# Pair products in one block, pair keys by transpositions, and fewer or cheaper sums on TensorE in a hybrid decoder layer

## Chip, cores and metric

One Trainium2 chip, all 8 cores, one program on each. The metric is device time in microseconds of the slowest core. Time before: 450.66 us, the median of 3 runs (450.3 to 522.9).

## What is computed

One layer of a causal decoder over 1024 rows of 1024 features, all in float32. What matters here:

```python
xn = rms_norm(h, attn_norm_w)
z = xn @ w_in                  # q | k | v of 3 groups | conv value | conv gate | memory q | gates
q = rms_norm(q per head, q_norm_w); k = rms_norm(k per head, k_norm_w)
# group g: causal attention with window and stride (128,1), (512,4), (2048,16), T5 bias
attn = sum over groups of softmax(lse) * dilated_window_attention(q, k, v)
u = causal_depthwise_conv(zc_val * sigmoid(zc_gate), 31 taps)
u = silu(layer_norm(u))        # mean and variance over 512 channels
M = cross attention of memory q (rms_norm per head) into 256 memory rows
h = h + (sig(g_A)*(attn@W_a) + sig(g_C)*(u@W_c) + sig(g_M)*(M@W_m)) @ w_out
h = h + (silu(gt) * a) @ w_down          # a, gt = conv3(rms_norm(h) @ w_up)
```

## The kernel before

Each core owns 128 rows of the output and 2 rows before them (ROWS = 130), for the last convolution. It computes the keys and values that these rows need itself, so cores do not talk. The work is a list of 62 steps (`plan`, line 144), and every engine goes through it in the same order, one step after the other:

- Token steps (k and v): 128 tokens against 512 columns of weights. Activations and weights are split into a high and a low part in the type F32R, and three products of 512 columns replace one in F32 (`three`, line 890, lines 891 to 893), 24 products a step. Eight steps make the keys of group 2, five those of group 1, two those of group 0, two those of the memory; two and two make values.
- Feature steps (q, gates, branches, out, up): 128 x 128 blocks of weights against 130 columns in plain F32 (`features_pe`, line 1149, product at line 1173). Each F32 product is two passes on TensorE, and appears as two records in the trace.
- Steps for scores, softmax, transpositions, mixing of values (lines 1529 and 1570), layer norm sums, and the feed-forward part, whose down projection is in split form.

Weights come in units of 512 KB (two blocks of 128 x 512) into a ring of 9 buffers called raw, and later into further places that have become free (`give_homes`, line 303). SyncE issues the loads in one fixed order; each waits until the buffer's former content is used (`entry_freed`, line 659), and loads behind it in the queue wait with it. For token steps ScalarE makes the high part (line 732) and VectorE the low part (line 743).

The parts that the change touches:

- Pair products. Two rows of keys or values lie ahead of the tiles of groups 1 and 0 (twice keys, once values). They are made in the step marked "pair" of a group by products of the 32-column form: the stationary side is `pairs` (32 columns, 2 used), the moving side the raw weights, 512 columns, and four such products run side by side in the four column groups of the array (`pair_pe`, line 807, product at line 816). The four column groups hold partial sums over different blocks of weights. A visit of four products stands behind the second unit of the step and one behind the fourth. ScalarE copies the result to k_pair or v_pair (line 826).
- Pair keys. In the next step TensorE sums the four partial sums and turns them with one product for each head: k_pair is stationary, and `chosen` (128 x 2, from the identity) moves (`kp_pe_sum`, line 828, product at line 834). VectorE copies the 8 columns (line 844), squares them; a product with ones (line 852), a power on GpSimd and a scaling follow.
- q's norm. After a q step ScalarE squares 520 columns from PSUM (line 1219); TensorE sums over partitions with a stationary matrix of ones, two products of 260 columns in F32 (`q_pe_sums`, line 1221, product at line 1225), in a token step behind the second unit, in a feature step behind the first. ScalarE takes the root (line 1233), VectorE inverts (line 1238) and scales (line 1244), and GpSimd spreads q to the layouts of the scores.
- Layer norm. `conv_sum` holds 4 planes of 128 channels x 130 rows. `ln_sum_pe` (line 1611, product at line 1615) adds all four with ones as stationary, VectorE centres (line 1629), ScalarE squares (line 1634), `ln_var_pe` (line 1619, product at line 1623) adds the squares, ScalarE takes the root and VectorE inverts and scales; SiLU on ScalarE (line 1651) writes bact_conv, which the conv branch step reads.

Of the kernel before, what the change touches and what calls it, by code (L numbers as in the profile page):

```python
# [8 lines left out]
F32 = mybir.dt.float32  # L9
F32R = mybir.dt.float32r  # L10
# [82 lines left out]
LN_TOTAL, LN_CENTRED, LN_SQUARED, LN_VAR_TOTAL, LN_ROOTED, LN_INVERTED, LN_NORMED, LN_SILU = range(1, 9)  # L93
# [209 lines left out]
def give_homes(steps, ring):  # L303
# [6 lines left out]
    for e in ring:  # L310
# [33 lines left out]
def build_program(nc):  # L344
# [63 lines left out]
    with ExitStack() as ctx:  # L408
# [5 lines left out]
        def at(name, offset, shape, dt=F32):  # L414
# [61 lines left out]
        q_rstd = at("q_rstd", TEMP_AT + 4096 + ROW4, [2, 2 * ROWS])  # L476
        p_t = at("p_t", TEMP_AT, [TILES, NH, PXW])
# [10 lines left out]
        vecs = at("vecs", o + 1024, [NV])  # L488
        o += 1024 + padded(NV * 4)
# [12 lines left out]
                 ("kp_raw", [NH * HALO]), ("kp_sq", [NH * HALO]), ("kp_ms", [NH * HALO]), ("kp_rstd", [NH * HALO]),  # L502
                 ("chosen", [HALO])]
        (minus_half, k_sum, k_ms, k_rstd, ss_x, ss_mem, eps_x, eps_mem, rstd_x, rstd_mem, ss_class, rstd_class, neg_max, sums_l,
         recip_l, eps, root_table, pair_ss, pair_ms, pair_rstd, kp_raw, kp_sq, kp_ms, kp_rstd, chosen) = (
# [63 lines left out]
        def sem(name):  # L569
# [16 lines left out]
        pair_used, pair_copied, chosen_set, kp_summed, kp_taken, kp_squared, kp_totalled, kp_meaned, kp_rstd_done, kp_done = (  # L586
            sem(n) for n in ("pair_used", "pair_copied", "chosen_set", "kp_summed", "kp_taken", "kp_squared", "kp_totalled",
# [6 lines left out]
        q_squared, q_summed, q_rooted, q_inverted, q_done, q_spread = (  # L594
            sem(n) for n in ("q_squared", "q_summed", "q_rooted", "q_inverted", "q_done", "q_spread"))
# [211 lines left out]
        def pair_pe(pe, st, half):  # L807
            which, bank = (1 if st.g == 1 else 0), st.n_pair % 2
            if half == 0:
                wait_banks(pe, bank)  # L810
                pe.wait_ge(pairs_done, 1)
            for j in range(4):
                k = 4 * half + j
                e = st.units[k // UNIT_K]
                wait_entry(pe, e)
                mm = nc.tensor.matmul(psum[32 * j:32 * j + 32, bank, :], pairs[:, which, k], raw_of(e)[:, k % UNIT_K],  # L816
# [1447 lines left out]
```

## Time and profile before

| | |
|---|---|
| median of 3 runs | 450.66 us |
| the profiled execution | 451.05 us |
| its span (slowest core, core 3) | 449.2 us |
| spans of the 8 cores | 446.1 to 449.2 us |
| busy: PE, PEld | 440.6 us (98%), 399.4 us (89%) |
| busy: VectorE, ScalarE, GpSimd | 236.0, 188.7, 60.4 us |
| granted TensorE clock, core 3 | 0.996 on the mean |
| moved by DMA | 106.61 MB, 237 GB/s |

PE is TensorE's products, PEld its loads of the stationary side, which overlap them; DVE is VectorE, ACT ScalarE, POOL GpSimd, SP SyncE. A record of a pass lasts longer than the distance to the next, since passes overlap in the array; what a group of passes costs is read from starts. In a timeline a row merges successive records of one kind, and its second number is the time from the first start to the last end. "issue" is idle time for which the profile shows no releaser.

### The profile page before, as it was taken

To read this page: it belongs to the slowest core of one execution; us is meant where nothing else is said; L and a number is where in the kernel's file an instruction comes from. 1 tells how busy PE (TensorE), PEld (TensorE's weight loads), DVE (VectorE), ACT (ScalarE), POOL (GpSimd) and SP (SyncE) were. 2 spreads that over 40 slices of the span, in tenths; PEclk is the share of its full clock that TensorE was granted. 3 is DMA by queue.
4 is the path that set the end of the run, shared out by engine and by line. 5 is a ranking of instruction groups with operands and counts; after the bars stand their busy time and mean duration, and the time that the engine had idled before them with its cause. 6 is when DMAs were issued, how large, how long until landed. Compare 5 with 4: busy or idle time off the path is not lost.

```text
span 449.2 us, 7873 instructions; the slowest of 8 cores (446.1 to 449.2 us)
## 1 busy us (share of the span) xinstructions
PE 440.6 (98%) x3148; PEld 399.4 (89%) x3148; DVE 236.0 (53%) x502; ACT 188.7 (42%) x348; POOL 60.4 (13%) x92
## 2 busy tenths in 40 slices
PE   7999999999999999999999999999999999999996
PEld 6777866899969878999999989989999999999995
DVE  1724383414733799288983701252237755555443
ACT  3674782224412573487113111582015644444341
POOL 1066531622214400000000002000000000000000
PEclk9899999999999999999999999999999999999999
DMA  7999935618068499645899994967999999995001
GB/s 200 320 330 266 294 103 152 201 31 323 0 188 307 126 323 331 224 146 188 266 319 325 332 322 152 324 212 269 327 330 336 343 317 328 347 341 202 1 2 47
DMA packets 32768, 106.61 MB, mean 237 GB/s; under 512 B 5547, under 2 KB 6971, under 8 KB 32699
## 3 DMA queue, kind: packets, MB, share of 16 engines
q1 hardware_dynamic: 31580, 101.92, 69.5%
q10 hardware_dynamic: 1152, 4.19, 3.0%
q8 instruction: 25, 0.41, 0.4%
q14 instruction: 11, 0.09, 0.1%
HBM read 105.53 MB, written 0.55 MB: 236 GB/s over the span
## 4 chain that ended last, share of the span: by engine, by line
PE 90%; DVE 3%; ACT 2%; DMA 2%; POOL 1%; issue 1%; SPq 0%; POOLq 0%
PE psum L1173 45%; PE psum L891 9%; PE psum L893 8%; PE psum L892 8%; PE psum L1529 5%; PE psum L1570 3%; DMA raw<-w_units 2%; PE psum L1113 1%; PE psum L816 1%; PE psum L955 1%; PE psum L971 1%; PE psum L1225 1%; PE psum L975 1%; DVE wlo L743 1%; POOL k_rstd L1089 1%
## 5 line engine op out<-in xcount | busy, mean ns | idle before, releaser
L1173 PE MATMUL psum<-own,raw 128*128 128x130 f32 (+1 forms) x768 | 92.4, 279 | 0.0
L1173 PEld LDWEIGHTS psum<-own,raw 128*128 128x128 f32 x768 | 90.4, 191 | 0.6 <-issue 0.4
L1173 PEld LDWEIGHTS psum<-hn,raw 128*128 128x128 f32 x640 | 72.8, 191 | 1.3 <-issue 0.7
L1173 PE MATMUL psum<-hn,raw 128*128 128x130 f32 x640 | 73.0, 275 | 0.5 <-DVE hn L1807 0.5
L891 PE MATMUL psum<-wlo,x_hi 128*128 128x512 f32 x120 | 49.7, 414 | 0.0
L893 PE MATMUL psum<-whi,x_lo 128*128 128x512 f32 x120 | 47.0, 392 | 0.0
L892 PE MATMUL psum<-whi,x_hi 128*128 128x512 f32 x120 | 46.8, 390 | 0.0
L1843 DVE SCALAR_TENSOR_TENSOR conv_up<-psum,vecs,conv_up 128x128 f32<-128x128 f32 x88 | 24.8, 345 | 36.8 <-ACT conv_up L1832 36.5
L743 DVE SCALAR_TENSOR_TENSOR wlo<-raw,norm_w,whi 128x512 fp32r<-128x512 f32 x48 | 33.5, 747 | 10.6 <-ACT whi L732 10.6
L732 ACT ACTIVATE whi<-raw,norm_w 128x512 fp32r<-128x512 f32 x48 | 31.2, 719 | 3.5 <-DMA raw<-w_units 3.1
L1609 DVE SCALAR_TENSOR_TENSOR conv_sum<-u,vecs,conv_sum 128x130 f32<-128x130 f32 x120 | 32.3, 349 | 0.0
L1074 ACT ACTIVATE k_sq<-psum 128x512 f32<-128x512 f32 x17 | 10.1, 596 | 50.5 <-PE psum L893 46.5
L891 PEld LDWEIGHTS psum<-wlo,x_hi 128*128 128x128 f32 x120 | 22.6, 188 | 7.7 <-issue 2.9
L1832 ACT ACTIVATE conv_up<-psum,vecs 128x128 f32<-128x128 f32 x44 | 16.5, 455 | 27.3 <-PE psum L1173 24.2
L1080 DVE TENSOR_REDUCE k_sum<-k_sq 128x4 f32<-128x512 f32 x17 | 11.5, 678 | 30.6 <-ACT k_sq L1074 30.6
L893 PEld LDWEIGHTS psum<-whi,x_lo 128*128 128x128 f32 x120 | 22.5, 188 | 5.0
L892 PEld LDWEIGHTS psum<-whi,x_hi 128*128 128x128 f32 x120 | 22.6, 188 | 4.0
L739 DVE TENSOR_TENSOR wlo<-raw,whi 128x1024 fp32r<-128x1024 f32 x22 | 25.9, 1219 | 0.0
L1238 DVE RECIPROCAL q_rstd<-q_rstd 128x260 f32<-128x260 f32 x8 | 14.2, 1773 | 21.5 <-ACT q_rstd L1233 21.5
L1095 DVE TENSOR_TENSOR k_normed<-psum,k_rstd 128x512 f32<-128x512 f32 x17 | 11.7, 691 | 23.1 <-POOL k_rstd L1089 23.1
L726 ACT CAST whi<-raw 128x1024 fp32r<-128x1024 f32 x22 | 22.8, 1049 | 2.5 <-PE psum L893 2.5
L1529 PE MATMUL psum<-p_t,x_class 128*128 128x204 f32 x128 | 22.4, 337 | 0.0
(258 smaller groups left out, 672.9 us busy)
## 6 DMA issues: line engine op xcount, KB each, us to landing
raw<-w_units SPq DMA_DIRECT2D x166, 512.0 KB, 9.0
raw<-x_tiles SPq DMA_DIRECT2D x8, 512.0 KB, 13.2
raw<-x_rows SPq DMA_DIRECT2D x8, 512.0 KB, 13.9
x_class<-x_classes ACTq DMA_DIRECT2D x8, 512.0 KB, 9.4
s_att<-bias_lines SPq DMA_DIRECT2D x24, 64.0 KB
raw<-mem_rows SPq DMA_DIRECT2D x2, 512.0 KB, 8.2
raw<-mem_tiles SPq DMA_DIRECT2D x2, 512.0 KB, 3.7
own<-x_own SPq DMA_DIRECT2D x1, 640.0 KB, 16.0
```

The source lines that it names most:

```text
L726: nc.scalar.copy(whi[:, e.m % SPLIT], raw_of(e)).then_inc(w_hi, 1)
L732: hi = nc.scalar.activation(whi[:, e.m % SPLIT, kk], raw_of(e)[:, kk], ACT.Copy, scale=norm_w[:, c:c + 1])
L739: nc.vector.tensor_tensor(lo, src, hi, ALU.subtract).then_inc(w_lo, 1)
L743: part = nc.vector.scalar_tensor_tensor(lo[:, kk], src[:, kk], norm_w[:, c:c + 1], hi[:, kk], ALU.mult, ALU.subtract)
L891: nc.tensor.matmul(dst, lhs[0], rhs[1], start=first, stop=False, skip_group_check=True)
L892: nc.tensor.matmul(dst, lhs[0], rhs[0], start=False, stop=False, skip_group_check=True)
L893: return nc.tensor.matmul(dst, lhs[1], rhs[0], start=False, stop=last, skip_group_check=True)
L1173: mm = nc.tensor.matmul(block(st.pair, f, 0, st.rows, st.rows), raw_of(e)[:, kk, f * P:(f + 1) * P], rhs[:, k, 0:st.rows], start=k == 0 an ...
L1529: mm = nc.tensor.matmul(heads[:, :, f * SEG:f * SEG + PXW], x_class[:, n, k * P:(k + 1) * P], p_t[:, n].rearrange("p h s -> p (h s)"), sta ...
L1609: nc.vector.scalar_tensor_tensor(conv_sum[:, f], src, weight, conv_sum[:, f], ALU.mult, ALU.add).then_inc(conv_done, 1)
L1832: b = nc.scalar.activation(conv_up[:, st.c % FFN_BUFS, f], block(st.pair, f, 0, OWN), ACT.Identity, bias=col(V_FB + up_channel(st, f)), sc ...
L1843: t = nc.vector.scalar_tensor_tensor(total, block(st.pair, f, back, OWN), up_weight(st, f, FFN_W - 1 - back), total, ALU.mult, ALU.add)
```

## The change

1. Both visits of a pair step are put together behind the fourth unit: 8 products in a row. One signal (`pair_used`) a step instead of two; the plan's estimate of when a pair group's buffers are free (`give_homes`) is later accordingly, which deals out homes and the order of frees anew.
2. k_pair is turned by four transpositions (128 x 128, ident moving) instead of the products with chosen; VectorE adds the four partial sums while it reads PSUM. `chosen` is gone.
3. q's squares are split: ScalarE converts them to F32R (q_sq_hi), VectorE subtracts (q_sq_lo), and TensorE adds both parts with ones in F32R: four products of 260 columns instead of two in F32. In a feature step they stand behind the second unit instead of the first.
4. VectorE adds layer norm's four planes to one, in two additions, ahead of the mean and ahead of the variance; TensorE makes one product for each instead of four.

```diff
@@ give_homes
         if e.kind == "native":
             gone = e.slot + (e.key[1] + 1) / 4
+        elif e.kind == "split" and e.pair:
+            gone = e.first + 1
@@ entry_freed
-                    eng.wait_ge(pair_used, 2 * st.n_pair + st.units.index(e) // 2 + 1)
+                    eng.wait_ge(pair_used, st.n_pair + 1)
@@ pair_pe
-        def pair_pe(pe, st, half):
+        def pair_pe(pe, st):
...
+            for half in range(2):
+                for j in range(4):
+                    k = 4 * half + j
+                    e = st.units[k // UNIT_K]
+                    wait_entry(pe, e)
+                    mm = nc.tensor.matmul(psum[32 * j:32 * j + 32, bank, :], pairs[:, which, k], raw_of(e)[:, k % UNIT_K],
+                                          start=half == 0, stop=half == 1, skip_group_check=True)
             mm.then_inc(pair_used, 1)
@@ kp_pe_sum -> kp_pe_turn, kp_dve_take
             for h in range(NH):
-                mm = nc.tensor.matmul(psum[:, st.kp_bank, h * HALO:(h + 1) * HALO], k_pair[:, h * HD:(h + 1) * HD], chosen[:],
-                                      start=True, stop=True, skip_group_check=True)
+                tr = nc.tensor.transpose(psum[:, st.kp_bank, h * P:(h + 1) * P], k_pair[:, h * HD:(h + 1) * HD], ident[:])
...
-            nc.vector.tensor_copy(kp_raw[:], psum[:, st.kp_bank, 0:NH * HALO]).then_inc(kp_taken, 1)
+            parts = psum[:, st.kp_bank, :].rearrange("p (h j r) -> p h r j", h=NH, j=4)[:, :, 0:HALO]
+            nc.vector.tensor_reduce(kp_raw[:].rearrange("p (h q) -> p h q", h=NH), parts, AX.X, ALU.add).then_inc(kp_taken, 1)
@@ tokens_pe
-                if "pair" in st.jobs and i % 2:
-                    pair_pe(pe, st, i // 2)
+                if "pair" in st.jobs and i == 3:
+                    pair_pe(pe, st)
@@ features_pe
-                if i == 0 and feature(st.it - 1, "q"):
+                if i == 1 and feature(st.it - 1, "q"):
                     q_pe_sums(pe, steps[st.it - 1])
@@ q_act_square, q_dve_low, q_pe_sums
             nc.scalar.activation(q_sq[:], pair_view(st.pair), ACT.Square).then_inc(q_squared, 1)
+            act.wait_ge(q_squared, st.i + 1)
+            if st.i:
+                act.wait_ge(q_done, st.i)
+            nc.scalar.copy(q_sq_hi[:], q_sq[:]).then_inc(q_high, 1)
+
+        def q_dve_low(dve, st):
+            dve.wait_ge(q_high, st.i + 1)
+            nc.vector.tensor_tensor(q_sq_lo[:], q_sq[:], q_sq_hi[:].bitcast(F32), ALU.subtract).then_inc(q_low, 1)
...
-            pe.wait_ge(q_squared, st.i + 1)
+            pe.wait_ge(q_low, st.i + 1)
             for half, bank in enumerate((6, 7)):
-                nc.tensor.matmul(psum[:, bank, 0:2 * ROWS], ones[:], q_sq[:, half], start=True, stop=True).then_inc(q_summed, 1)
+                nc.tensor.matmul(psum[:, bank, 0:2 * ROWS], ones_r[:], q_sq_hi[:, half], start=True, stop=False, skip_group_check=True)
+                nc.tensor.matmul(psum[:, bank, 0:2 * ROWS], ones_r[:], q_sq_lo[:, half], start=False, stop=True,
+                                 skip_group_check=True).then_inc(q_summed, 1)
@@ ln_add_dve, ln_add_squares_dve, ln_sum_pe, ln_var_pe
+        def ln_add_dve(dve):
+            dve.wait_ge(conv_done, len(conv_order))
+            nc.vector.tensor_tensor(product[:, 0:2], conv_sum[:, 0:2], conv_sum[:, 2:4], ALU.add).then_inc(ln_chain, 1)
+            dve.wait_ge(ln_chain, LN_HALVED)
+            nc.vector.tensor_tensor(product[:, 2], product[:, 0], product[:, 1], ALU.add).then_inc(ln_chain, 1)
...
-            pe.wait_ge(conv_done, len(conv_order))
-            for f in range(FT):
-                mm = nc.tensor.matmul(psum[:, 6, 0:ROWS], ones[:], conv_sum[:, f], start=f == 0, stop=f == FT - 1)
-            mm.then_inc(ln_chain, 1)
+            pe.wait_ge(ln_chain, LN_ADDED)
+            nc.tensor.matmul(psum[:, 6, 0:ROWS], ones[:], product[:, 2], start=True, stop=True).then_inc(ln_chain, 1)
@@ VectorE's loop over the steps
                     if k_prev:
                         k_dve_sum(dve, prev)
+                    elif feature(it - 1, "q"):
+                        q_dve_low(dve, prev)
...
-                    if it == 1:
-                        dve.wait_ge(ident_loaded, 16)
-                        nc.vector.tensor_reduce(chosen[:], ident[:].rearrange("p (j c) -> p c j", j=4)[:, 0:HALO], AX.X,
-                                                ALU.add).then_inc(chosen_set, 1)
...
+                    if it == LN_SUM_IT - 1:
+                        ln_add_dve(dve)
                     if it == LN_SUM_IT:
                         ln_centre_dve(dve)
+                    if it == LN_SUM_IT + 1:
+                        ln_add_squares_dve(dve)
```

`ln_add_squares_dve` and `ln_var_pe` change in the same way, with centred_sq and product[:, 3]. ones_r, made once by VectorE, holds ones in F32R; q_sq_hi lies where q_rstd lies, q_sq_lo where q_sq lies.

On TensorE, in the first pair step (keys of group 1, tile 3), the rows before show a visit of pair products (L816, raw weights against pairs) between the split products of the second and third unit:

```order
L893 MATMUL psum<-whi,x_lo_69 128x512
L816 MATMUL psum<-raw_50,pairs 32x512 x2
L816 MATMUL psum<-raw_51,pairs 32x512 x2
L891 MATMUL psum<-wlo,x_hi_64 128x512
L892 MATMUL psum<-whi,x_hi_64 128x512
```

Now, at the end of the same step, all four units' pair products stand together (L820), ahead of the transpositions of the normed keys of the step before (L1116):

```order
L895 MATMUL psum<-whi,x_hi_64 128x512
L896 MATMUL psum<-whi,x_lo_69 128x512
L820 MATMUL psum<-raw_50,pairs 32x512 x2
L820 MATMUL psum<-raw_51,pairs 32x512 x2
L820 MATMUL psum<-raw_52,pairs 32x512 x2
L820 MATMUL psum<-raw_53,pairs 32x512 x2
L1116 MATMUL psum<-ident,k_normed 128x128 x4
L894 MATMUL psum<-wlo,x_hi_63 128x512
```

The first visit has moved behind 12 more split products; the second stays where it was. On TensorE, in the key step that follows the first q step, the sums of q's squares stood so (L1225):

```order
L892 MATMUL psum<-whi,x_hi_61 128x512
L893 MATMUL psum<-whi,x_lo_66 128x512
L1225 MATMUL psum<-q_sq,ones 128x260 x2
L891 MATMUL psum<-wlo,x_hi_61 128x512
L892 MATMUL psum<-whi,x_hi_61 128x512
```

and stand now in the same place as four products (L1236 and L1237):

```order
L896 MATMUL psum<-whi,x_lo_66 128x512
L1236 MATMUL psum<-q_sq_hi,ones_r 128x260
L1237 MATMUL psum<-q_sq_lo,ones_r 128x260
L1236 MATMUL psum<-q_sq_hi,ones_r 128x260
L1237 MATMUL psum<-q_sq_lo,ones_r 128x260
L894 MATMUL psum<-wlo,x_hi_61 128x512
```

Nothing else moves there. On VectorE, around the layer norm and the scores of the memory attention (neg_max), the rows before are:

```order
L1080 TENSOR_REDUCE k_sum<-k_sq 128x4
L1095 TENSOR_TENSOR k_normed<-psum,k_rstd 128x512
L1629 SCALAR_TENSOR_TENSOR centred<-psum,conv_sum 128x520
L743 SCALAR_TENSOR_TENSOR wlo<-raw_51,norm_w,whi 128x512 x2
L743 SCALAR_TENSOR_TENSOR wlo<-raw_178,norm_w,whi 128x512 x2
L1678 TENSOR_REDUCE neg_max<-psum 128x1 x5
```

and now:

```order
L1098 TENSOR_TENSOR k_normed<-psum,k_rstd 128x512
L1626 TENSOR_TENSOR product<-conv_sum 128x260
L1628 TENSOR_TENSOR product<-product 128x130
L1650 SCALAR_TENSOR_TENSOR centred<-psum,conv_sum 128x520
L747 SCALAR_TENSOR_TENSOR wlo<-raw_52,norm_w,whi 128x512 x2
L747 SCALAR_TENSOR_TENSOR wlo<-raw_180,norm_w,whi 128x512 x2
L1632 TENSOR_TENSOR product<-centred_sq 128x260
L1634 TENSOR_TENSOR product<-product 128x130
L1699 TENSOR_REDUCE neg_max<-psum 128x1 x5
```

Two additions stand ahead of the centring, and two between the low parts of the weights and the score maxima. SyncE's queue keeps its 209 rows; in it the store of the sums of squares and the 16 small loads of ss_class stand one and two unit loads earlier than before.

## Rows read from the trace of the kernel before

**Rows 1.** The page: TensorE's busy time, and the chain that ended last, by engine.

```profile
PE 440.6 (98%) x3148; PEld 399.4 (89%) x3148; DVE 236.0 (53%) x502; ACT 188.7 (42%) x348; POOL 60.4 (13%) x92
...
PE 90%; DVE 3%; ACT 2%; DMA 2%; POOL 1%; issue 1%; SPq 0%; POOLq 0%
```

**Rows 2.** Waits of PE, longest first: us in total, times, longest.

```profile
PE psum L971 <- ACT whi L732: 2.1, 1, 2.1
PE psum L949 <- DVE ones L2103: 1.1, 1, 1.1
PE psum L1113 <- DVE k_normed L1095: 0.7, 2, 0.6
PE psum L1173 <- DVE hn L1807: 0.5, 1, 0.5
```

**Rows 3.** Stretches: length, busy PE, PEld, DVE, ACT, POOL, granted clock, DMA share, GB/s.

```profile
9.70:25.00 15.30, 13.58 (x52) 10.74 (x53) 8.37 (x12) 9.53 (x14) 0.19 (x1) 0.89 1.00 320
...
68.00:137.00 69.00, 69.00 (x438) 58.23 (x431) 30.92 (x42) 20.60 (x32) 18.93 (x28) 1.00 0.49 156
```

**Rows 4.** Timeline around one visit of pair products: start, us, engine, line.

```profile
128.78 0.39 PE L893 MATMUL psum<-whi,x_lo 128*128 128x512 f32 x1
...
129.10 1.07 PE L816 MATMUL psum<-raw,pairs 128*32 128x512 f32 x8
...
130.43 0.39 PE L892 MATMUL psum<-whi,x_hi 128*128 128x512 f32 x1
```

**Rows 5.** Groups by line and form: busy us, mean ns of one, idle before.

```profile
L739 DVE TENSOR_TENSOR wlo<-raw,whi 128x1024 fp32r<-128x1024 f32 x22 | 25.9, 1219 | 0.0
L726 ACT CAST whi<-raw 128x1024 fp32r<-128x1024 f32 x22 | 22.8, 1049 | 2.5 <-PE psum L893 2.5
...
L816 PE MATMUL psum<-raw,pairs 128*32 128x512 f32 x48 | 6.4, 605 | 0.0
...
L1868 DVE TENSOR_TENSOR g_lo<-gated,g_hi 128x256 fp32r<-128x256 f32 x11 | 4.7, 425 | 5.2 <-ACT g_hi L1864 5.2
L1864 ACT CAST g_hi<-gated 128x256 fp32r<-128x256 f32 x11 | 4.5, 405 | 21.5 <-DVE gated L1858 21.5
```

**Rows 6.** Timeline around one visit of the products with chosen.

```profile
132.73 0.39 PE L893 MATMUL psum<-whi,x_lo 128*128 128x512 f32 x1
...
134.08 0.39 PE L892 MATMUL psum<-whi,x_hi 128*128 128x512 f32 x1
```

**Rows 7.** Timeline around four transpositions of normed keys.

```profile
79.04 0.39 PE L893 MATMUL psum<-whi,x_lo 128*128 128x512 f32 x1
...
79.27 0.60 PE L1113 MATMUL psum<-ident,k_normed 128*128 128x128 f32 x4
...
79.94 0.39 PE L892 MATMUL psum<-whi,x_hi 128*128 128x512 f32 x1
```

**Rows 8.** Timeline behind the first q step: square on ScalarE, sums on TensorE.

```profile
93.66 0.60 ACT L1219 ACTIVATE q_sq<-psum 128x520 f32<-128x520 f32 x1 [6.34 <-PE psum L1173]
...
95.97 0.40 PE L893 MATMUL psum<-whi,x_lo 128*128 128x512 f32 x1
95.98 0.86 PEld L1225 LDWEIGHTS psum<-q_sq,ones 128*128 128x128 f32 x4
...
97.31 0.40 PE L892 MATMUL psum<-whi,x_hi 128*128 128x512 f32 x1
```

**Rows 9.** The chain that ended last, at the sums: start, us, passes.

```profile
96.37 0.88 PE psum L1225 x4
...
287.88 0.90 PE psum L1615 x8
...
296.76 0.89 PE psum L1623 x8
```

**Rows 10.** Timelines of ScalarE and TensorE from the variance to the conv branch.

```profile
296.80 0.69 ACT L1487 ACTIVATE vx_t<-psum,rstd_mem 128x512 f32<-128x512 f32 x1 [0.65 <-PE psum L893]
...
300.94 1.66 ACT L1651 ACTIVATE bact_conv<-centred,vecs 128x130 f32<-128x130 f32 x4 [0.47 <-DVE centred L1645]
...
304.06 3.74 PE L1173 MATMUL psum<-bact_conv,raw 128*128 128x130 f32 x32
```

**Rows 11.** Timeline of SyncE's queue: the small loads of ss_class.

```profile
88.23 10.06 SPq L702 DMA_DIRECT2D ss_class<-squares  x16
```

More of the change, by code:

```diff
@@ L92 @@
 PAIRS_SQUARED, PAIRS_SUMMED, PAIRS_TOTALLED, PAIRS_MEANED, PAIRS_RSTD = range(1, 6)
-LN_TOTAL, LN_CENTRED, LN_SQUARED, LN_VAR_TOTAL, LN_ROOTED, LN_INVERTED, LN_NORMED, LN_SILU = range(1, 9)
+(LN_HALVED, LN_ADDED, LN_TOTAL, LN_CENTRED, LN_SQUARED, LN_SQ_HALVED, LN_SQ_ADDED, LN_VAR_TOTAL, LN_ROOTED, LN_INVERTED, LN_NORMED,
+ LN_SILU) = range(1, 13)
 KEY_W = 2 * P + 2 * A16 * 4
@@ L476, in build_program @@
         q_rstd = at("q_rstd", TEMP_AT + 4096 + ROW4, [2, 2 * ROWS])
+        q_sq_hi, q_sq_lo = (at(f"q_sq_{part}", TEMP_AT + 4096 + n * ROW4, [2, 2 * ROWS], F32R) for n, part in ((1, "hi"), (0, "lo")))
         p_t = at("p_t", TEMP_AT, [TILES, NH, PXW])
@@ L487, in build_program @@
         ones = at("ones", o + 512, [P])
-        vecs = at("vecs", o + 1024, [NV])
-        o += 1024 + padded(NV * 4)
+        ones_r = at("ones_r", o + 1024, [P], F32R)
+        vecs = at("vecs", o + 1536, [NV])
+        o += 1536 + padded(NV * 4)
         valid_sb = at("valid_sb", o, [ROWS])
@@ L585, in build_program @@
         pairs_scaled, pairs_done = (sem(n) for n in ("pairs_scaled", "pairs_done"))
-        pair_used, pair_copied, chosen_set, kp_summed, kp_taken, kp_squared, kp_totalled, kp_meaned, kp_rstd_done, kp_done = (
-            sem(n) for n in ("pair_used", "pair_copied", "chosen_set", "kp_summed", "kp_taken", "kp_squared", "kp_totalled",
+        pair_used, pair_copied, kp_turned, kp_taken, kp_squared, kp_totalled, kp_meaned, kp_rstd_done, kp_done = (
+            sem(n) for n in ("pair_used", "pair_copied", "kp_turned", "kp_taken", "kp_squared", "kp_totalled",
                              "kp_meaned", "kp_rstd_done", "kp_done"))
@@ L593, in build_program @@
             sem(n) for n in ("tok_done", "k_squared", "k_summed", "k_meaned", "k_rstd_done", "k_scaled", "k_turned", "k_copied"))
-        q_squared, q_summed, q_rooted, q_inverted, q_done, q_spread = (
-            sem(n) for n in ("q_squared", "q_summed", "q_rooted", "q_inverted", "q_done", "q_spread"))
+        q_squared, q_high, q_low, q_summed, q_rooted, q_inverted, q_done, q_spread = (
+            sem(n) for n in ("q_squared", "q_high", "q_low", "q_summed", "q_rooted", "q_inverted", "q_done", "q_spread"))
         scores_done, scores_added, max_done, exp_done, recip_done, probs_done = (
@@ L805, in pairs_dve_scale @@
                                     .to_broadcast([P, 2, KT, HALO]), ALU.mult).then_inc(pairs_done, 1)
-        def pair_pe(pe, st, half):
+        def pair_pe(pe, st):
             which, bank = (1 if st.g == 1 else 0), st.n_pair % 2
[L809 to L816, printed above, removed]
-                                      start=half == 0, stop=half == 1, skip_group_check=True)
+            wait_banks(pe, bank)
+            pe.wait_ge(pairs_done, 1)
+            for half in range(2):
[5 more added lines that the diff above has]
+                                          start=half == 0, stop=half == 1, skip_group_check=True)
             mm.then_inc(pair_used, 1)
@@ L1010, in tokens_pe @@
                 if i == 1 and st.kind == "k" and step(st.it - 1, "k") and "pair" in steps[st.it - 1].jobs:
-                    kp_pe_sum(pe, steps[st.it - 1])
+                    kp_pe_turn(pe, steps[st.it - 1])
                 if i == 0 and st.kind == "k" and step(st.it - 2, "k") and "pair" in steps[st.it - 2].jobs:
@@ L1620, in ln_var_pe @@
             wait_banks(pe, 6)
-            pe.wait_ge(ln_chain, LN_SQUARED)
-            for f in range(FT):
-                mm = nc.tensor.matmul(psum[:, 6, 0:ROWS], ones[:], centred_sq[:, f], start=f == 0, stop=f == FT - 1)
-            mm.then_inc(ln_chain, 1)
+            pe.wait_ge(ln_chain, LN_SQ_ADDED)
+            nc.tensor.matmul(psum[:, 6, 0:ROWS], ones[:], product[:, 3], start=True, stop=True).then_inc(ln_chain, 1)
             frees((6,), (ln_chain, LN_ROOTED))
@@ L2103, in _ @@
                 nc.vector.memset(ones[:], 1.0).then_inc(ones_set, 1)
+                dve.wait_ge(ones_set, 1)
+                nc.vector.tensor_copy(ones_r[:], ones[:])
                 dve.wait_ge(table_zeroed, 1)
```

21 lines of the change are left out of this document (12 added, 9 removed).

## Prediction

> **What bounds the kernel now.** I read the page first. TensorE is busy 98% of the span and carries 90% of the chain that ended last [rows 1]; a busy TensorE can still be a waiting one, so the waits view comes next. TensorE's longest wait for work of another engine is 2.1 us, in the opening steps; behind that come 1.1, 0.7 and 0.5 us, and none names a transfer [rows 2]. The table of stretches says the same by place: from 68 to 137 us TensorE is busy for all 69.00 us at a granted clock of 1.00 (its upper level, 2.4 GHz), while VectorE and ScalarE are busy 30.92 and 20.60 us; only the opening, 9.7 to 25 us, has idle time and a mean clock of 0.89 [rows 3]. So between the first step and the tail of the last one, time is the sum of what TensorE issues, and an edit is worth what it takes out of that row, unless the work it puts on the other engines arrives too late.
>
> Prices on TensorE are read as what a group adds to the stream. In a token step a product of 512 columns in split form (F32R) starts every 0.23 us. For a group in between I take the start of the last product ahead, the start of the second product behind, and subtract two pitches (0.46 us).
>
> **Part 1, pair products in one block.** One visit of four products (eight passes, since each F32 product is two) runs from the product at 128.78 to the one at 130.43: 1.65 - 0.46 = 1.19 us [rows 4]. One pass lasts 0.605 us on the average [rows 5] and the eight cover 1.07 us, so two batches of four start 1.07 - 0.61 = 0.46 us apart; two batches stream for 0.91 us, and 0.28 us of the visit is entering and leaving the 32-column form. Six visits become three: 3 x 0.28 = 0.84 us less, with the same 48 passes. From below it is 0, if third and fourth batches pay again; from above 3 x 0.35 = 1.05 us. The block stands where the second half stood, so the copies of k_pair and v_pair start no later. The Trainium skill, TensorEngine Tiling (Array Packing), section Key Properties, has TensorE drained at each change of tiling mode; by that rule the whole 0.28 us belongs to the change and none to a batch, which supports the middle value against 0.
>
> **Part 2, transpositions for pair keys.** Four products with a moving side of 2 columns (eight passes) cost 134.08 - 132.73 - 0.46 = 0.89 us [rows 6]. Four transpositions of a 128 x 128 block with ident moving cost 79.94 - 79.04 - 0.46 = 0.44 us [rows 7], one pass each. Twice 0.45 is 0.90 us; bounds 0.8 and 1.0. VectorE sums 32 values instead of copying 8 and loses its reduction into chosen; both are tenths of a microsecond on an engine that waited for this product. I cost them at 0. If that cover were gone, one such instruction would cost about 0.2 us.
>
> **Part 3, q's squares in split form.** A visit of two F32 products of 260 columns (four passes) costs 97.31 - 95.97 - 0.46 = 0.88 us [rows 8]. Now there are four F32R products of 260 columns in one pass each. The trace has F32R at 512 columns alone, 0.23 us. If streaming sets the price, 260 columns are 0.117 us, and the eight passes with 2 columns show that weights of 128 columns can follow at 0.89 / 8 = 0.11 us, so loading doesn't forbid it. That gives 0.47 us a visit and 4 x 0.41 = 1.64 us less. The other bound is the price of the 512-column product whatever the width: 0.92 us a visit, 0.16 us more in all. I take the first, since F32 passes do scale: 260 columns at 0.22 us, 130 at 0.112 us [rows 9]. The Trainium skill, TensorE: Matmul & The Clock Gate, section Back-to-back issue gap, has 81 ns for 128 columns and 131 ns for 512 in a stream of load and product pairs; an estimate from that page is 98 ns for 260, and the sum would be 0.3 us lower. The 0.23 us of this trace at 512 columns disagrees with it, so the rows decide.
>
> What stands in front is longer: square, then a conversion on ScalarE, then a subtraction on VectorE. At the first of these steps the square runs 93.66 to 94.26 [rows 8]. A conversion takes 405 ns for 256 columns and 1049 ns for 1024, so some 0.63 us for 520; the subtraction 425 and 1219 ns, so 0.70 us [rows 5]. The low part is there at about 95.65, and the weights of the sums loaded at 95.98 [rows 8]: 0.3 us to spare. The other two places in token steps repeat it with no less. At the fourth the sums now follow the second unit of the branch step, 16 passes or 1.79 us later, which covers the 1.3 us of new chain. Behind the new conversion on ScalarE stand the copy of k_t, splits and the square roots; behind the subtraction on VectorE the splits and reciprocals. All come about 0.6 us later, and q_t feeds scores several steps on. In the step of q 2 the conversion also waits for q_done of the q before; that is ready just before the square ends. I cost the waits at 0; if the cover is gone, each visit loses what is missing, up to the 0.4 us it gained.
>
> **Part 4, layer norm.** Eight passes cost 0.90 and 0.89 us [rows 9], 0.112 us a pass; two passes stay. 2 x 6 x 0.112 = 1.34 us less. The two additions ahead of the mean stand after VectorE's last work of that part, long before TensorE comes. Those ahead of the variance stand in front of the score maxima: 260 columns at 0.42 us by the row with 256 columns [rows 5] and 130 at some 0.25 us put them and the exponentials 0.65 us back. ScalarE then copies vx_t at about 296.8 instead of as soon as the product ends, so its chain to bact_conv, which ended at 300.94 + 1.66 = 302.60, stays where it is, while TensorE would come to the product that reads it at 304.06 - 1.34 = 302.72 [rows 10]. What is late next is this wait: I take 0.1 us for it, between 0 and the 0.65 us of the additions.
>
> **Loads.** Both halves' buffers of a pair group are freed with pair_used at the block's end. The plan accounts for that, and the queue of SyncE keeps its 209 rows: loads that stood behind the first half now go ahead of it, and the 16 small loads of ss_class, 10.06 us of issuing [rows 11], come two unit loads earlier. TensorE waits for no transfer now [rows 2]; I cost this at 0, between 0 and +2 us, as weights for the step of q 2 are the ones issued right behind that stretch.
>
> **Sum.** 0.84 + 0.90 + 1.64 + 1.34 - 0.10 = 4.62 us. The profiled execution took 451.05 us around a span of 449.2 us, so 446.4 us; that is 0.9898, and on the median of 450.66 us it is 446.0 us. The forecast's own range is 444.8 to 447.2.
>
> **Rivals.** (a) TensorE waits for q_sq_lo. For it: 0.3 us to spare on a sum of two estimates and three handoffs. Against it: both engines are idle there. If all four gains go, 447.6 us. (b) The split products don't scale with columns: 0.23 us each. For it: no row of F32R under 512 columns. Against: F32 scales. Time 446.0 + 1.64 + 0.16 = 447.8 us. (c) The slower side: a split product of 260 columns costs as much as a whole F32 product of that width, 0.44 us. Sixteen are 7.04 us against 3.52 before; with the other 2.98 us gained, 0.5 us more than before, 451.2 us. It decides from (3.52 + 2.98) / 16 = 0.41 us a product on. Only the missing row speaks for it. (d) Loads come late in the step of q 2 or of the first pair group because of the new order in SyncE's queue; 448.0 us with the upper bound above. (e) Eight more transpositions let the clock fall. In rows: 15.3 us at 0.89 cost 1.7 us [rows 3]; two such falls make 449.4 us. Against it, rows 3 show 1.00 over a stretch with the transpositions of seven key steps. The Trainium skill, TensorE: Matmul & The Clock Gate, section Part 4: PE-mode transpose, says that they don't count as busy for the clock; this trace's 1.00 does not bear out a loss.
>
> **How the numbers follow.** Forecast 0.74, (a) 0.11, (b) 0.08, (c) 0.02, (d) 0.03, (e) 0.02. The range 444.7 to 448.0 holds the forecast, (a), (b) and part of (d); a repetition on another chip moves by some tenths. A change of 2% (9 us) is about what a measurement of this kernel can tell from no change: no case reaches it on either side, so faster and slower keep 0.01 and 0.02 for what I haven't seen.
>
> **What would show it.** In the changed trace: one visit of 16 pair passes costing near 2.1 us; transpositions of k_pair at 0.44 us a visit; four split products starting 0.12 us apart, and TensorE's busy row without a new wait on VectorE's subtraction; two passes in each layer norm sum; bact_conv's release at most 0.2 us late; SyncE's loads not named among TensorE's waits. I am wrong if the pitch of the split products is 0.2 us or more, if a wait of over 0.3 us stands ahead of q's sums, or if the gap to before is under 3 us with all prices as said.

## The result and the profile after

The changed kernel takes 448.54 us (median of 7 runs) against 450.68 us of the kernel before on the same chip. The ratio is 0.9935 with a 95% interval of 0.992 to 0.995, some 2.9 us less. The plain difference of the two medians is 2.1 us; one of the 7 runs on either side had a lower clock on one die and took over 510 us, and the ratio leaves these out. The profiled execution took 448.06 us around a span of 446.2 us, 2.99 us less than before. The forecast was 4.6 us less, 446.0 us. So the sign is as forecast and the change stays under 2%, and some 1.7 us of the gain are missing (2.0 us by the count of starts below).

The page of the kernel after: TensorE's work, and the chain that ended last by engine, to be held against [rows 1].

```profile
PE 435.7 (98%) x3128; PEld 394.9 (88%) x3128; DVE 241.3 (54%) x510; ACT 191.7 (43%) x352; POOL 61.6 (14%) x92
...
PE 69%; DVE 9%; issue 9%; DMA 5%; POOL 5%; ACT 2%; SPq 0%; POOLq 0%; ACTq 0%; DVEq 0%
```

TensorE has 20 passes fewer, as the change has it (2 x 4 for the pair keys, 2 x 6 in layer norm), and is busy 4.9 us less. But VectorE's share of the chain rose from 3% to 9%. A chain can pass through another engine without a loss, so the waits of TensorE decide (us in total, times, longest):

```profile
PE psum L974 <- ACT whi L736: 2.2, 1, 2.2
PE psum L952 <- DVE ones L2124: 1.1, 1, 1.1
PE psum L1116 <- DVE k_normed L1098: 1.1, 4, 0.6
PE psum L894 <- DVE wlo L747: 0.9, 1, 0.9
PE psum L1176 <- DVE hn L1828: 0.5, 1, 0.5
PE psum L790 <- DVE pair_ss L784: 0.5, 1, 0.5
PE psum L1236 <- ACT k_t L1139: 0.4, 1, 0.4
```

Beside [rows 2], the first two and hn are old. New are the wait for wlo, the one for k_t ahead of q's sums, the one for pair_ss in the opening, and two more waits for k_normed. (The wait for pair_ss comes and goes with the opening: core 2 of the kernel before has it with 0.2 us.) No transfer is named.

The prices of the groups are as forecast, read as in the prediction (last product ahead, second product behind, less 0.46 us). Core 3, the transpositions of k_pair, and the sums of the first q (four passes, two of them shown):

```profile
74.72 0.39 PE L896 MATMUL psum<-whi,x_lo 128*128 128x512 f32 x1
74.94 0.60 PE L837 MATMUL psum<-ident,k_pair 128*128 128x128 f32 x4
...
75.61 0.39 PE L895 MATMUL psum<-whi,x_hi 128*128 128x512 f32 x1
...
94.83 0.39 PE L896 MATMUL psum<-whi,x_lo 128*128 128x512 f32 x1
95.06 0.28 PE L1236 MATMUL psum<-q_sq_hi,ones_r 128*128 128x260 f32 x1
95.19 0.28 PE L1237 MATMUL psum<-q_sq_lo,ones_r 128*128 128x260 f32 x1
...
95.78 0.40 PE L895 MATMUL psum<-whi,x_hi 128*128 128x512 f32 x1
```

The visit of transpositions costs 75.61 - 74.72 - 0.46 = 0.43 us (0.44 forecast). The split products of 260 columns start 0.12 us apart, and their visit costs 95.78 - 94.83 - 0.46 = 0.49 us (0.47 forecast). So these prices don't explain what is missing.

**Where it went.** The start of one and the same product in two traces gives how far one kernel is ahead at that place. I count from the second product behind the transpositions of normed keys at 62.50 us, behind which both programs differ in nothing but the change; core 2 shows it with no drop of its clock. Before, core 2:

```profile
62.50 0.39 PE L892 MATMUL psum<-whi,x_hi 128*128 128x512 f32 x1
...
440.96 0.39 PE L892 MATMUL psum<-whi,g_hi 128*128 128x512 f32 x1
```

After, core 2, the same two products:

```profile
61.78 0.39 PE L895 MATMUL psum<-whi,x_hi 128*128 128x512 f32 x1
...
437.59 0.40 PE L895 MATMUL psum<-whi,g_hi 128*128 128x512 f32 x1
```

The kernel after is 0.72 us ahead at the first and 3.37 us at the second: 2.65 us are the change's, 0.72 us come from the opening. The table has the same difference stage by stage (us against before; negative is a gain; the three rows in bold are where most of it is lost). Steps are counted as in the plan of 62; the values step is the one that makes values with a pair block; the cover of a wait is the work of TensorE that runs while the other engine finishes.

| stage of TensorE | forecast | after | parts alone | which part |
|---|---|---|---|---|
| first pair block (keys, step 9) | -0.28 | -0.40 | -0.39 | pair |
| its pair keys | -0.45 | -0.45 | -0.43 | keys |
| sums of the first q | -0.41 | -0.41 | -0.41 | q |
| sums of the second q | -0.41 | -0.41 | -0.40 | q |
| **keys' transpositions in step 16** | 0 | +0.39 | +0.36 | q |
| **second pair block and sums of the third q (step 17)** | -0.69 | -0.13 | -0.30 and -0.39 | pair, q |
| its pair keys | -0.45 | -0.41 | -0.43 | keys |
| **pair block of the values step** | -0.28 | +0.85 | +0.86 | pair |
| sums of the last q | -0.41 | -0.40 | not read | q |
| layer norm, both sums | -1.24 | -1.28 | -1.31 | layer norm |
| all | -4.62 | -2.65 | | |

The column "parts alone" is from the experiments below. Three places lose 1.13 + 0.39 + 0.56 = 2.08 us against the forecast; the first pair block gives 0.12 us more, and layer norm 0.04. The same count on the other seven cores gives 2.4 to 2.7 us in all, so core 2 is no exception.

**The values step**, core 3. Before, [rows 2] had no wait here; TensorE after:

```profile
162.01 0.39 PE L896 MATMUL psum<-whi,x_lo 128*128 128x512 f32 x1
163.27 0.50 PE L894 MATMUL psum<-wlo,x_hi 128*128 128x512 f32 x1 [0.87 <-DVE wlo L747]
163.62 0.40 PE L895 MATMUL psum<-whi,x_hi 128*128 128x512 f32 x1
...
165.94 0.39 PE L896 MATMUL psum<-whi,x_lo 128*128 128x512 f32 x1
166.25 1.92 PE L820 MATMUL psum<-raw,pairs 128*32 128x512 f32 x16
...
168.45 0.40 PE L895 MATMUL psum<-whi,x_hi 128*128 128x512 f32 x1
```

and VectorE after:

```profile
161.81 2.73 DVE L747 SCALAR_TENSOR_TENSOR wlo<-raw,norm_w,whi 128x512 fp32r<-128x512 f32 x4
```

The third unit's low part is the first half of the row at 161.81 (two of its four instructions) and ends at about 163.18, while TensorE is done with the second unit at 162.24. In the kernel before, core 3, the same place reads:

```profile
164.43 1.06 PE L816 MATMUL psum<-raw,pairs 128*32 128x512 f32 x8
165.42 0.50 PE L891 MATMUL psum<-wlo,x_hi 128*128 128x512 f32 x1
```

```profile
163.87 2.73 DVE L743 SCALAR_TENSOR_TENSOR wlo<-raw,norm_w,whi 128x512 fp32r<-128x512 f32 x4
```

There the low part ended at about 165.24, and TensorE came at 165.42, because a pair visit stood in between: it came 0.2 us late for a wait that the visit hid. The block itself is as cheap as forecast, 168.45 - 165.94 - 0.46 = 2.05 us (2.1). But the hole costs 163.62 - 162.01 - 0.46 = 1.15 us.

**Step 16 and step 17**, core 3, VectorE after:

```profile
112.20 1.77 DVE L1251 RECIPROCAL q_rstd<-q_rstd 128x260 f32<-128x260 f32 x1
113.89 0.63 DVE L1083 TENSOR_REDUCE k_sum<-k_sq 128x4 f32<-128x512 f32 x1
...
116.75 0.69 DVE L1098 TENSOR_TENSOR k_normed<-psum,k_rstd 128x512 f32<-128x512 f32 x1 [0.90 <-POOL k_rstd L1092]
...
120.48 0.76 DVE L1257 SCALAR_TENSOR_TENSOR q_t<-psum,vecs,q_rstd 128x520 f32<-128x520 f32 x1
122.00 0.97 DVE L1230 TENSOR_TENSOR q_sq_lo<-q_sq,q_sq_hi 128x520 fp32r<-128x520 f32 x1 [0.75 <-ACT q_sq_hi L1226]
```

ScalarE after:

```profile
112.04 0.60 ACT L1077 ACTIVATE k_sq<-psum 128x512 f32<-128x512 f32 x1 [0.57 <-PE psum L896]
...
120.03 0.61 ACT L1222 ACTIVATE q_sq<-psum 128x520 f32<-128x520 f32 x1 [4.94 <-PE psum L1176]
121.33 0.63 ACT L1226 CAST q_sq_hi<-q_sq 128x520 fp32r<-128x520 f32 x1 [0.69 <-DVE q_t L1257]
121.86 1.20 ACT L1139 ACTIVATE k_t<-psum,vecs 128x512 f32<-128x512 f32 x1
```

The squares of the keys are ready at 112.64 here, but the inversion of the q before is running, and k_sum starts at 113.89, 1.25 us later. In the kernel before, core 3, the squares ended at 114.64 and the inversion held k_sum up by no more than 0.14 us:

```profile
113.09 1.77 DVE L1238 RECIPROCAL q_rstd<-q_rstd 128x260 f32<-128x260 f32 x1
114.78 0.63 DVE L1080 TENSOR_REDUCE k_sum<-k_sq 128x4 f32<-128x512 f32 x1
```

Two things put the inversion in the way. ScalarE's conversion of the q before pushes whi, wlo and with them the inversion back: it starts 6.14 us behind the start of that q's square, 5.46 before, 0.68 us more. And TensorE, quicker through that q's sums, brings the keys' squares 0.43 us forward. GpSimd is slower there as well:

```profile
114.63 0.68 POOL L1088 TENSOR_SCALAR k_ms<-k_sum,eps_x 128x4 f32<-128x4 f32 x1 [8.53 <-DVE k_sum L1083]
115.39 1.32 POOL L1092 TENSOR_TENSOR k_rstd<-k_ms,minus_half 128x4 f32<-128x4 f32 x1
```

and before:

```profile
115.51 0.27 POOL L1085 TENSOR_SCALAR k_ms<-k_sum,eps_x 128x4 f32<-128x4 f32 x1 [7.85 <-DVE k_sum L1080]
115.86 1.01 POOL L1089 TENSOR_TENSOR k_rstd<-k_ms,minus_half 128x4 f32<-128x4 f32 x1
```

k_normed ends 5.40 us after the start of the keys' squares in the changed kernel, and 3.87 us after it in the kernel before. Of the 1.53 us between, 1.11 are k_sum's later start and 0.72 GpSimd's two longer instructions, less 0.31 because k_normed no longer stands behind a low part. Why GpSimd takes longer was not tested; it does so in experiment 2 too, and not in experiments 4 and 8. TensorE had 1.29 us to spare there, and now waits. Then the third q: its square ends at 120.64, the conversion waits for q_t until 121.24, since q_sq_hi lies where q_rstd lies, and the low part is there at 122.97. TensorE, from which one pair visit was taken, was done with the unit ahead at 122.58:

```profile
122.35 0.39 PE L896 MATMUL psum<-whi,x_lo 128*128 128x512 f32 x1
123.12 0.39 PE L1236 MATMUL psum<-q_sq_hi,ones_r 128*128 128x260 f32 x1 [0.38 <-ACT k_t L1139]
```

### The profile page after: what moved, and what is told of

It is laid out like the page before. It is cut to its first block, busy times and chain, and to the rows that moved or that the text cites. A ratio compares the mean times of both kernels' runs of the same rounds, so it can differ in the third digit from the quotient of the medians.

```text
span 446.2 us, 7848 instructions; the slowest of 8 cores (443.5 to 446.2 us)
## 1 busy us (share of the span) xinstructions
PE 435.7 (98%) x3128; PEld 394.9 (88%) x3128; DVE 241.3 (54%) x510; ACT 191.7 (43%) x352; POOL 61.6 (14%) x92
## 4 chain that ended last, share of the span: by engine, by line
PE 69%; DVE 9%; issue 9%; DMA 5%; POOL 5%; ACT 2%; SPq 0%; POOLq 0%; ACTq 0%; DVEq 0%
PE psum L1176 39%; PE psum L894 6%; PE psum L896 5%; PE psum L895 5%; PE psum L1542 5%; DMA raw<-x_tiles 4%; PE psum L1583 3%; DVE wlo L747 2%; POOL k_rstd L1092 2%; DMA raw<-w_units 2%; POOL s_att L2095 1%; DVE neg_max L1346 1%; PE psum L820 1%; POOL k_ms L1088 1%; DVE q_rstd L1251 1%
## 5 line engine op out<-in xcount | busy, mean ns | idle before, releaser
L1542 PEld LDWEIGHTS psum<-p_t,x_class 128*128 128x128 f32 x128 | 21.4, 190 | 0.7
```

What stands on the lines that cost most here:

```text
L1542: mm = nc.tensor.matmul(heads[:, :, f * SEG:f * SEG + PXW], x_class[:, n, k * P:(k + 1) * P], p_t[:, n].rearrange("p h s -> p (h s)"), sta ...
```

## The experiments

Ten kernels were run, in three groups, each group beside the kernel before on its own chip. Apart from the ratios I read each trace as in the table above, core 2, from the same product on. On the chip of the first group the granted clock fell behind 200 us in every kernel (its kernel before took 469.13 us), so the traces of that group are compared up to 200 us only, where core 2's clock from 62 us on is 1.00, and their ratios carry little. Experiment 4 is compared only up to step 17, since its clock on core 2 was 0.81 from 160 to 174 us.

**1. Pair block alone.** The kernel before with `pair_pe`, `pair_used` and `give_homes` of the change.

```diff
-                if "pair" in st.jobs and i % 2:
-                    pair_pe(pe, st, i // 2)
+                if "pair" in st.jobs and i == 3:
+                    pair_pe(pe, st)
```

> The kernel before with only the pair products of three steps put into one block each. By the prediction's term it gains 3 x 0.28 = 0.84 us. By the theory formed from the two traces it gains about 0.4 us in the first keys step, 0 to 0.2 in the second (there the old first visit stood right ahead of q's sums and shared a change of tile with them), and loses about 0.9 in the values step, where the old first visit was the work that covered VectorE's low part of the third unit: TensorE waits there about 1 us for wlo. Sum: 0.1 to 0.5 us slower than before. If the loads that now wait longer for their buffers are to blame instead, a wait for raw stands in TensorE's list and none for wlo.

Ratio 1.000 (0.998 to 1.002). Trace: -0.39 in step 9, -0.30 in step 17 (more than the 0 to 0.2 expected there), +0.86 in the values step; 0.17 us slower than before by 200 us. Core 3 at the values step:

```profile
164.07 0.50 PE L893 MATMUL psum<-wlo,x_hi 128*128 128x512 f32 x1 [0.90 <-DVE wlo L745]
```

The wait comes with this part alone, names VectorE's low part and no transfer. The part that was to gain 0.84 us gains nothing.

**2. Split sums alone.** The kernel before with ones_r, q_sq_hi, q_sq_lo and the four products (the hunks of q in the diff above).

> The kernel before with only the sums of q's squares in split form. By the prediction's term: 4 x 0.41 = 1.64 us faster. By the theory from the traces: 0.40 for each of the four visits, less about 0.4 us ahead of the keys' transpositions of step 16 (ScalarE's cast puts its high parts back, VectorE's inversion then stands ahead of the sums of the keys' squares), and no wait ahead of the third q's sums, since the first pair visit still stands ahead of them and covers the chain: 1.1 to 1.4 us faster. If the wait ahead of the third q's sums comes from the split form itself and not from the pair visit that went, it is 0.5 us less.

Ratio 0.998 (0.995 to 1.001). Trace: -0.41, -0.40, then +0.36 ahead of the keys' transpositions of step 16, -0.39 at the third q: 0.85 us by 200 us, and with the -0.40 that after shows for the last q 1.25 us. The third q has no wait here: the pair visit ahead of its sums still covers the longer chain. So the 0.56 us lost in step 17 belongs to neither part; it is there only when both are.

**3. Block of the values step one unit earlier.**

```diff
-                if "pair" in st.jobs and i == 3:
+                if "pair" in st.jobs and i == (2 if st.kind == "v" else 3):
```

> The kernel after, with the pair block of the values step put ahead of the products of its last unit instead of behind them (its raw weights are there long before). Theory: it doesn't cover the wait for wlo of the unit ahead of it unless that unit is the last of the four; TensorE waits about 1.0 us for one wlo, and if this is the unit that now follows the block the wait goes and the kernel is 1.0 to 1.3 us faster than after, 4.0 to 4.3 faster than before. If the wait stands ahead of the third unit, nothing changes (3.0 faster than before). If TensorE's arrival isn't what the wait hangs on, but VectorE itself is late against before, the wait stays at 1 us in both cases.

Ratio 0.995 (0.993 to 0.998). The values step stands at +0.80 against before, +0.85 in after: nothing changed, and the 0.9 us wait for wlo is there. It stands ahead of the third unit, and the block is behind it in both. I should have read that from the rows before running it: in after, core 3, TensorE's products from 159.37 to 162.01 us are twelve, two units of six.

**4. Second and third q in whole form**, the other two split.

```diff
+            if st.i in (1, 2):
+                pe.wait_ge(q_squared, st.i + 1)
+                for half, bank in enumerate((6, 7)):
+                    nc.tensor.matmul(psum[:, bank, 0:2 * ROWS], ones[:], q_sq[:, half], start=True, stop=True).then_inc(q_summed, 1)
...
+                return
```

> The kernel after, with the squares of the second and third q (steps 14 and 16) summed in whole form again, the first and the last stay split. If the split form gave its 0.41 us in each, this is 0.8 us slower than after (2.2 us faster than before). By the theory from the traces both gains were spent on waits of TensorE (about 0.4 us ahead of the keys' transpositions, about 0.5 ahead of the third q's sums), so it is within 0.3 us of after (2.7 to 3.3 faster than before), and neither wait is seen.

Ratio 0.997 (0.995 to 0.999). Counted as above, the trace stands at -1.59 behind step 17, where after stands at -1.41. TensorE has two visits at 0.88 us in it in place of two at 0.49, 0.8 us more to do, and is 0.18 us ahead all the same: in the changed kernel the split form of these two q's was worth less than nothing. Neither wait is seen.

**5. Block of the values step behind the second unit.**

```diff
-                if "pair" in st.jobs and i == 3:
+                if "pair" in st.jobs and i == (1 if st.kind == "v" else 3):
```

> The kernel after, with the pair block of the values step alone put behind the products of its second unit (all four raw units are there by then). Theory of the lost cover: the 16 passes (1.9 us) stand ahead of the third unit, whose wlo VectorE hands over about 1.0 us after TensorE asks for it, so the wait goes and the values step gives back 1.1 to 1.3 us: 1.1 to 1.3 faster than after by 200 us of the trace, 4.1 to 4.3 faster than before. Rival (the wait comes from VectorE being late of itself or from the loads): the block only moves, the wait stays or goes elsewhere, nothing gained.

446.85 us, ratio 0.9919 (0.9904 to 0.9934). Core 1, TensorE:

```profile
162.19 1.92 PE L820 MATMUL psum<-raw,pairs 128*32 128x512 f32 x16
164.04 0.50 PE L894 MATMUL psum<-wlo,x_hi 128*128 128x512 f32 x1
```

VectorE's row for the same low parts:

```profile
161.70 2.73 DVE L747 SCALAR_TENSOR_TENSOR wlo<-raw,norm_w,whi 128x512 fp32r<-128x512 f32 x4
```

The low part is there at about 163.07, TensorE comes at 164.04. The values step goes from +0.85 to -0.34 against before: 1.19 us gained by moving one block, with no work less. VectorE was never late of itself.

**6. Sums of the third q one unit later.**

```diff
-                if i == 1 and feature(st.it - 1, "q"):
+                if i == (2 if "pair" in st.jobs else 1) and feature(st.it - 1, "q"):
```

> The kernel after, with the sums of the third q's squares one unit later (behind the third unit of the second pair step, not behind its second). Theory: TensorE asks for q_sq_lo and the bank 0.69 us later, the chain q_t, cast, low part is done, and the wait ahead of these sums goes: 0.45 to 0.6 us faster than after by 150 us of the trace. Rival (the 0.6 us missing in this step are the price of the pair block beside split sums, not a wait): no change.

448.08 us, ratio 0.9937 (0.9922 to 0.9952). Step 17 goes from -0.13 to -0.72 (forecast: -0.69), 0.59 us, and stays ahead to the end (-3.25 against -2.65); the wait on k_t is gone from the list. The ratio alone would not have shown it.

**7. All three blocks behind the second unit**, so in step 17 the block stands right ahead of q's sums.

```diff
-                if "pair" in st.jobs and i == 3:
+                if "pair" in st.jobs and i == 1:
```

> The kernel after, with all three pair blocks behind the second unit of their step, in the second keys step thus right ahead of the sums of the third q's squares. Theory: both waits go at once, and it is 1.6 to 1.9 us faster than after (about 4.7 faster than before). Rival (moving a block only moves a wait, since the third unit's products come 1.9 us later, and with them everything on ScalarE and VectorE): no more than the sum of the two runs before less what shows up as a new wait.

447.32 us, ratio 0.9929 (0.9912 to 0.9945); in the trace 4.41 us ahead of before, 1.76 more than after. Stages: -0.26, -0.81 and -0.35 for the three blocks. By its ratio it is no better than experiment 5, though its trace is 0.52 us further ahead from 62 us on. The ratio goes by the slowest core and the two intervals overlap; the mean span of the eight cores over the six runs of each is 443.5 us here and 443.9 in experiment 5, which is the difference that the traces show.

**8. The same, and the inversion moved.**

```diff
                     if feature(it - 1, "q") and prev.i != 1:
                         q_dve_invert(dve, prev, 0)
                     if feature(it - 2, "q"):
+                        if steps[it - 2].i == 1:
+                            q_dve_invert(dve, steps[it - 2], 0)
```

> As the run before, and VectorE's first inversion of the second q's roots moved behind the scaling of the keys of step 15, into idle time in which it waits for GpSimd's k_rstd. Theory: the sum of the keys' squares starts when ScalarE's squares are there (1.2 us earlier), k_normed is there before TensorE asks, and the 0.4 us ahead of its transpositions go: 0.3 to 0.4 us faster than the run before. Rival (GpSimd or ScalarE sets k_normed, not VectorE's order): no change, or a later q_t.

445.31 us, ratio 0.9882 (0.9868 to 0.9896): faster than the kernel before by 5.3 us and the fastest of all here. From 62 us on the trace is 4.81 us ahead, 0.40 more than experiment 7, all of it in step 16 (+0.37 becomes -0.01). Only this 0.40 us is shown to be the inversion's; the medians of the two experiments are 2.0 us apart (4 and 6 runs), and the rest of that is not explained. Core 3, VectorE:

```profile
112.04 0.69 DVE L1083 TENSOR_REDUCE k_sum<-k_sq 128x4 f32<-128x512 f32 x1 [0.41 <-ACT k_sq L1077]
...
114.59 0.68 DVE L1098 TENSOR_TENSOR k_normed<-psum,k_rstd 128x512 f32<-128x512 f32 x1
...
116.52 3.41 DVE L1251 RECIPROCAL q_rstd<-q_rstd 128x260 f32<-128x260 f32 x2
119.96 0.76 DVE L1257 SCALAR_TENSOR_TENSOR q_t<-psum,vecs,q_rstd 128x520 f32<-128x520 f32 x1
```

k_sum no longer waits for the inversion, k_normed no longer waits for k_rstd, and q_t pays little for it: counted from the start of the keys' squares (111.41 us here) it starts 8.55 us later, against 8.44 in the changed kernel.

**9. Pair keys alone.** The kernel before with `kp_pe_turn` and its reduction, without chosen.

> The kernel before with only the pair keys turned by transpositions (the tile chosen is gone). By the prediction's term: 2 x 0.45 = 0.90 us faster, and by the steps read in the trace of after 0.45 and 0.41 us, 0.86 together, nothing anywhere else. If VectorE's reduction of the turned keys (in place of a copy) delays its chain, a wait for k_normed grows in the step behind and some of it is lost.

450.68 against 450.95 us, ratio 0.998 (0.996 to 1.000). Trace: -0.43 and -0.43, -0.87 at the end, nothing elsewhere.

**10. Layer norm alone.** The kernel before with the two pairs of additions and single products.

> The kernel before with only the layer norm's planes added on VectorE. By the prediction's term: 1.34 less 0.10 us for a wait on bact_conv, 1.24 us faster. By the steps read in the trace of after: 0.78 and 0.54, 1.32 us, with no wait for bact_conv. If VectorE's two additions ahead of each sum delay what stands behind them there (bact_conv, the scores of the cross attention), TensorE waits within 20 us behind them and less than 1 us is left.

449.74 us, ratio 0.997 (0.996 to 0.999). Trace: -0.66 and -0.65, -1.35 at the end with no new wait behind.

The four parts are the whole change. Alone they give +0.17, -1.25, -0.87 and -1.35, together -3.30; the change gives -2.65. Of the 0.65 us between, 0.56 are the third q's sums, where the pair part takes the cover from the q part; the rest, under 0.1, is spread.

## Why the prediction was right and where it was wrong

**Prices.** Right: pair block 2.05 us (2.1 forecast), transpositions 0.43 (0.44), split visit 0.49 (0.47) at 0.12 us apart. That settles rivals (b) and (c). A block that loses two of four changes of form gains 0.26 to 0.30 us where it stands between split products (experiments 7 and 1), against 0.28; next to the transpositions it gained 0.39. The Trainium skill, TensorEngine Tiling (Array Packing), section Key Properties, has TensorE drained at each change of tiling mode; the trace agrees, with these 0.26 to 0.30 us for a pair of changes.

**Pair block, 0.84 us: the step that failed most.** "The block stands where the second half stood, so the copies of k_pair and v_pair start no later." True, and beside the point: I asked who waits for the block, and not what the first visit had covered. It had covered wlo of the third unit in the values step, with 0.2 us to spare. Taking 1.18 us of work from there opened a hole of 1.15 us and put the work at a place where it covered nothing. In place of 3 x 0.28 the part is worth -0.17 us (experiment 1); with the block behind the second unit it is worth its price (5, 7). I had looked for waits in the trace of before, and a wait that is just hidden isn't in that list.

**q's squares, 1.64 us.** The price held at all four. Three sentences failed. "The other two places in token steps repeat it with no less": the third has a different chain, and a neighbour that the same change removes. "That is ready just before the square ends": q_done, the signal that q_t is written, came 0.60 us after the square. "All come about 0.6 us later ... I cost the waits at 0": in step 16 an inversion of 1.77 us stands ahead of the keys' sum in both kernels. Before, it held the sum up by 0.14 us at most; now, 0.68 us later and with the squares 0.43 us earlier, by 1.25 us, and TensorE lost 0.39 us. An engine busy half the time still has an order, and a short delay can put a long instruction in the way. Rival (a) came true in part: 0.4 to 0.6 us once, not four times, and the wait named is k_t, which is queued behind the conversion and ended at 123.06, 0.09 us behind the low part; experiments 2, 4 and 6 show that it hangs on the chain and on TensorE's earlier arrival together. By the ratio the kernel stands at 447.7 us, closer to the 447.6 of rival (a) than to the forecast, but by coincidence: most of what is missing was lost in the values step and in step 16, of which (a) says nothing.

**Pair keys, 0.90, and layer norm, 1.24.** Right: 0.86 and 1.28 us. The 0.10 us for bact_conv wasn't needed:

```profile
299.21 1.67 ACT L1672 ACTIVATE bact_conv<-centred,vecs 128x130 f32<-128x130 f32 x4 [0.47 <-DVE centred L1666]
```

```profile
301.09 1.62 PE L1176 MATMUL psum<-bact_conv,raw 128*128 128x130 f32 x13
```

It ends at 300.88, 0.21 us ahead of the product that reads it (the row shows the first 13 of its 32 passes). **Loads, clock:** no transfer in the list, granted clock 1.00 from 68 to 137 us on core 3 as before; rivals (d) and (e) are out.

**What would make it wrong.** I had written that I am wrong if a wait of over 0.3 us stands ahead of q's sums, or if the gap is under 3 us with all prices as said. The first came true (0.4), the second as well by the ratio (2.9 us). What each group of passes costs was right, and so was that the time is the sum of TensorE's row; the sum was too large, as cover was costed only for what the change adds and not for what it takes away. By the ratio the time (447.7 us) lies near the upper end of the stated range: the range was wide enough for the waits, the terms at 0 were not.

## What to carry to other kernels

Work on a full engine is also the cover of what runs beside it. Before an edit takes a group out of the stream or moves it, look up, for the first product behind it, when its operands became ready; the distance from there to the product's start is the most that the edit can gain there. Where a group has to stand somewhere, put it ahead of the operand that is ready last: that placement was worth more here (1.2 us in one step) than the saving that caused the move. With gains of tenths of a microsecond, compare the starts of the same product in two traces.

## What the runs showed of the hardware

The opening differs between executions by more than most of the parts here. Up to 62 us the code of experiments 5, 7 and 8 and of after is the same, yet against before their core 2 stands at -0.32, +0.72, +0.23 and -0.72 us there. The other cores of these executions stand between -2.5 and +1.9 us. What sets it wasn't tried.

On one chip the granted clock fell in the later part of every kernel. Core 0 of experiment 1 (stretch, busy PE, PEld, DVE, ACT, POOL, granted clock, DMA share, GB/s):

```profile
100.00:140.00 40.00, 40.00 (x266) 34.95 (x265) 21.28 (x26) 13.22 (x24) 11.11 (x25) 1.00 0.62 201
...
200.00:250.00 50.00, 50.00 (x377) 49.54 (x376) 35.48 (x110) 16.01 (x39) 0.00 (x0) 0.91 0.83 274
...
350.00:400.00 50.00, 49.85 (x355) 48.24 (x355) 27.69 (x63) 22.71 (x41) 0.00 (x0) 0.86 0.95 317
```

TensorE is busy for all or nearly all of the three stretches; what differs is its clock. The later two are means: on the same core the granted clock is 0.81 from 217 to 231 us and 1.00 from 232 to 240, so it falls for a time and comes back. On the chip of the kernel before, core 0 was granted 1.00 in all three stretches. The kernel before took 469 us on the one chip against 451 on the others.

The subtraction into q_sq_lo took 0.70 us three times and 0.97 us at the third q. There GpSimd's copies of q_t ran from 121.31 to 123.2 us; at the other three it was idle. That this is the cause was not tested.
